# Up-projection by seven quarter products instead of eight, in three passes of 704 rows

## What was changed

The up-projection of a pair of column tiles (256 weight columns, a "unit"; 22 units) is a product of a 2 x 2 block of weights (512 x 128 each) with a 2 x 2 block of activations (512 channels x 352 rows each). In place of the eight block products, the Winograd form of Strassen's method makes seven products of sums of blocks and adds them up. The rows are cut into three passes of 704 instead of two of 1056. The weight sums S1 to S4 and the high and low parts of all seven weight operands are made once, in the project stage: the sums and low parts on GpSimd, the high parts on ScalarE, between its own pieces of work; SyncE loads the raw weights and stores each operand (512 KB) in DRAM. In the feed stage the seven operands of a unit are loaded into seven slots, and a slot is refilled for the other half of the iteration as soon as its product is done. Each pass makes the seven activation operands (four of them sums, T1 to T4) after its norm. TensorE chains four of the products in one PSUM bank, from which ScalarE copies the value after each (`take`); VectorE adds these to the two other banks (`join`), and the two taps follow. The memory keys (`mkT`) lend their place to the project stage: they are stored in DRAM at its start and loaded back at its end.

```diff
+LONG = 8448
+NP = 7
+HK = KC // 2
+NIT = FT // 2
+UNITS = 2 * NIT
+B11, T1, T2, B21, T3, T4, B22 = range(NP)
+A11, S1, S2, A12, S3, A22, S4 = range(NP)
+SPLIT_ORDER = (A11, S3, S1, A22, A12, S2, S4)
+SPLIT_SLOT = {A11: 1, S3: 0, S1: 2, A22: 0, A12: 1, S2: 3, S4: 2}
+SPLIT_USE = {A11: (2, 0), S3: (2, 0), S1: (2, 0), A22: (2, 1), A12: (2, 1), S2: (1, 0), S4: (2, 1)}
+SUM_ORDER = (S3, S1, S2, S4)
...
+        def units_of(pair):
+            if first(pair):
+                return [0]
+            return [3 * pair - 2 + w for w in range(3)]
+        def share(items, part, parts):
+            return items[len(items) * part // parts:len(items) * (part + 1) // parts]
...
+            def move(v, what):
+                if isinstance(what, int):
+                    r = SPLIT_SLOT[what]
+                    sp.wait_ge(split_lo, NP * v + SPLIT_ORDER.index(what) + 1)
+                    sp.dma_start(split_tile(t, v, what), split[:, r].rearrange("p a k n -> p (a k n)").bitcast(F32)).then_inc(split_stored[r], 16)
+                    return
+                quarters, sums, lows = what
+                sp.wait_ge(sums_made, 4 * v + sums)
+                sp.wait_ge(split_lo, NP * v + lows)
+                for q in quarters:
+                    load_quarter(v + 1, q)
+            MOVES = (A11, S3, S1, ((0, 1), 3, 1), A22, ((2,), 2, 4), A12, S2, S4, ((3,), 4, 5))
+            def moves(pair, part):
+                for v, what in share([(v, what) for v in units_of(pair) for what in MOVES], part, 4):
+                    if not (isinstance(what, tuple) and is_last(v, UNITS)):
+                        move(v, what)
             def load_next(n, u, T, i):
...
+            sp.dma_start(keep["mkT"][:, :, :, :].rearrange("p a h n -> p (a h n)").bitcast(F32), t["mkT"]).then_inc(keep["mkT_back"], 16)
...
+            def low(v, what):
+                pool.wait_ge(split_hi, NP * v + SPLIT_ORDER.index(what) + 1)
+                pool.tensor_tensor(split[:, SPLIT_SLOT[what], 1], split_source(what), split[:, SPLIT_SLOT[what], 0].bitcast(F32), ALU.subtract).then_inc(split_lo, 1)
+            def add_up(v, what, x, y, op):
+                split_free(pool, v, what)
+                pool.tensor_tensor(split[:, SPLIT_SLOT[what], 1].bitcast(F32), x, y, op).then_inc(sums_made, 1)
+            def unit(v):
+                pool.wait_ge(raw_in[0], 16 * (v + 1))
+                pool.wait_ge(raw_in[1], 16 * (v + 1))
+                add_up(v, S3, a11, a21, ALU.subtract)
+                low(v, A11)
+                pool.wait_ge(raw_in[2], 16 * (v + 1))
+                add_up(v, S1, a21, a22, ALU.add)
+                low(v, S3)
+                pool.wait_ge(sums_made, 4 * v + 2)
+                add_up(v, S2, split_source(S1), a11, ALU.subtract)
+                pool.wait_ge(sums_made, 4 * v + 3)
+                low(v, S1)
+                low(v, A22)
+                low(v, A12)
+                pool.wait_ge(raw_in[3], 16 * (v + 1))
+                add_up(v, S4, a12, split_source(S2), ALU.subtract)
+                pool.wait_ge(sums_made, 4 * v + 4)
+                low(v, S2)
+                low(v, S4)
+            unit(0)
+            with pool.Fori(1, UNITS) as v:
+                unit(v)
...
+            def split_high(v, what):
+                if what in QUARTER:
+                    act.wait_ge(raw_in[QUARTER[what]], 16 * (v + 1))
+                    split_free(act, v, what)
+                else:
+                    act.wait_ge(sums_made, 4 * v + SUM_ORDER.index(what) + 1)
+                act.activation(split[:, SPLIT_SLOT[what], 0], split_source(what), ACT.Copy).then_inc(split_hi, 1)
...
+                    if not first(n):
+                        pair, half = (i, 0) if u else (i - 1, 1)
+                        for v, what in share([(v, what) for v in units_of(pair) for what in SPLIT_ORDER], 4 * half + g, 8):
+                            split_high(v, what)
...
+PASSES = 3
+R = ROWS // PASSES
+SUB = R // 2
+LAST = SEQ - R * (PASSES - 1)
+EDGES = [(a, min(a + P, R)) for a in range(0, R, P)]
...
+            for slot in range(NP):
+                if slot >= 3:
+                    sp.wait_ge(product[(slot - 3) // 2], KC // 2)
+                sp.dma_start(up_w[:, slot].rearrange("p a k n -> p (a k n)").bitcast(F32), split_tile(t, 0, slot)).then_inc(up_loaded, 16)
+            sp.wait_ge(up_loaded, 16 * NP)
...
+def mix_tiles(up_w):
+    halves = [up_w[:, slot].rearrange("p a k n -> p (a k) n") for slot in range(3, 7)]
+    return halves[0::2], halves[1::2]
+def split_tile(t, unit, slot):
+    return t["w_split"][:, bass.ds(unit, 1)].rearrange("p v s n -> p (v s) n")[:, slot]
...
+            def load_slots(it, h, slots):
+                for slot in slots:
+                    if h:
+                        sp.wait_ge(made[0], NP * it + slot + 1)
+                    else:
+                        sp.wait_ge(made[1], NP * (it - 1) + slot + 1)
+                    sp.dma_start(up_w[:, slot].rearrange("p a k n -> p (a k n)").bitcast(F32), split_tile(t, it + NIT * h, slot)).then_inc(w_loaded[slot], 16)
...
+            def load(it):
+                load_down(it)
+                load_slots(it, 1, range(0, 5))
+                last = is_last(it, NIT)
+                if not last:
+                    load_slots(it + 1, 0, (0,))
+                load_slots(it, 1, (5, 6))
+                if not last:
+                    load_slots(it + 1, 0, range(1, NP))
...
+            def split_down(it):
                 pool.wait_ge(down_loaded, 16 * (it + 1))
...
+                if not first(it):
                     for u in range(2):
...
+                        pool.wait_ge(partial[u], it * (PARTIALS // 2))
+                pool.tensor_tensor(down_hi[:, :, :], raw_down[:, :, :], ones[:, 0:1].unsqueeze(1).broadcast_to([P, 2, D]), ALU.mult).then_inc(down_high, 1)
+                pool.wait_ge(down_high, it + 1)
+                pool.tensor_tensor(down_lo[:, :, :], raw_down[:, :, :], down_hi[:, :, :].bitcast(F32), ALU.subtract).then_inc(down_ready, 1)
...
+            def product(it, h, slot):
+                bank, begins = {A11: (BANK_A, True), S1: (BANK_C, True), S2: (BANK_A, False), A12: (BANK_E, True),
+                                S3: (BANK_A, False), A22: (BANK_A, False), S4: (BANK_C, False)}[slot]
+                if h or not first(it):
+                    pe.wait_ge(w_loaded[slot], 16 * (2 * it + h))
+                if first(it) and h == 0:
+                    pe.wait_ge(n_lo[slot], 1)
+                if first(it) and h == 1 and slot == A11:
                     pe.wait_ge(normed, KC)
...
+                if slot == A11 and not first(it):
+                    pe.wait_ge(taken[h], 4 * it)
+                if slot == S1 and not first(it):
+                    pe.wait_ge(joined[h], 3 * it)
+                if slot in (S2, S3, A22):
+                    pe.wait_ge(taken[h], 4 * it + {S2: 1, S3: 2, A22: 3}[slot])
+                if slot == S4:
+                    pe.wait_ge(joined[h], 3 * it + 2)
+                out = ps_u[:, h, bank, 0:SUB]
+                for k in range(HK):
+                    for n, (a, b) in enumerate(((0, nhi), (0, nlo), (1, nhi))):
+                        ins = pe.matmul(out, up_w[:, slot, a, k, :], b[:, slot, k, :], start=(begins and k == 0 and n == 0), stop=(k == HK - 1 and n == 2),
+                                        skip_group_check=True)
+                ins.then_inc(made[h], 1)
...
+            def body(it):
+                for slot in (A11, S1, S2, A12, S3):
+                    product(it, 0, slot)
+                product(it, 1, A11)
+                product(it, 0, A22)
+                product(it, 0, S4)
+                if not first(it):
+                    down(it - 1, range(0, PARTIALS - 1))
+                for slot in (S1, S2, A12, S3):
+                    product(it, 1, slot)
+                if not first(it):
+                    down(it - 1, range(PARTIALS - 1, PARTIALS))
+                product(it, 1, A22)
+                product(it, 1, S4)
...
+            def take(it, h, slot):
+                n = {A11: 0, S2: 1, S3: 2, A22: 3}[slot]
+                act.wait_ge(made[h], NP * it + slot + 1)
+                if n < 3:
+                    order = {0: 1, 1: 3, 2: 2}[n]
+                    if h:
+                        act.wait_ge(joined[0], 3 * it + order)
+                    elif not first(it):
+                        act.wait_ge(joined[1], 3 * (it - 1) + order)
+                    act.activation(sums[:, n, :], ps_u[:, h, BANK_A, 0:SUB], ACT.Copy).then_inc(taken[h], 1)
+                    return
+                if h:
+                    act.wait_ge(convolved[0], 2 * it + 1)
+                elif not first(it):
+                    act.wait_ge(convolved[1], 2 * (it - 1) + 1)
+                for lo, hi, shift in pieces(0, SUB):
+                    ins = act.activation(up[:, 1, lo + shift:hi + shift], ps_u[:, h, BANK_A, lo:hi], ACT.Copy)
```

(135 more changed lines are left out.)

418 lines of the change are left out of this document (200 added, 218 removed).

## The computation

```python
D_MODEL = 1024; SEQ = 2048; DEC_SEQ = 64; D_FF = 2816; CONV_W = 3
...
def out_and_ffn(x, a_pool, a_attn, a_mem, conv_hist, lw):
    h = x + jnp.concatenate([a_pool, a_attn, a_mem], axis=-1) @ lw['w_out']
    n = rms_norm(h, lw['norm2'])
    up = n @ lw['w_up']                       # (rows, 1024) @ (1024, 5632)
    T = up.shape[1]
    ext = jnp.concatenate([conv_hist, up], axis=1)
    c = lw['conv_b']
    for j in range(CONV_W):
        c = c + ext[:, j:j + T] * lw['conv_w'][j]
    g, val = jnp.split(c, 2, axis=-1)
    y = h + (jax.nn.silu(g) * val) @ lw['w_down']
    return y, ext[:, -(CONV_W - 1):]
```

## Baseline

| what | of the kernel before |
|---|---|
| median of three executions | 3260.57 us |
| span of the profiled execution | 3261.1 us |
| TensorE (PE) busy, of the span | 2991.8 us, 92% |
| VectorE (DVE) busy | 2006.0 us, 62% |
| ScalarE (ACT) busy | 1161.8 us, 36% |
| GpSimd (POOL) busy | 1275.2 us, 39% |
| products of the up-projection | 6336, 352 columns each |
| products of the down-projection | 3168, 352 columns each |
| bytes moved by DMA | 200.47 MB, mean 61 GB/s |

### Its profile

How to read it: one execution, slowest core, us unless ns; L and a number is a source line. 1 busy time by engine, 2 the same in 40 slices (tenths; PEclk the granted TensorE clock), 3 DMA queues, 4 the chain that set the end, 5 groups by cost and what they waited for, 6 DMA issues and landing times. The chain is left out here.

```text
span 3261.1 us, 49598 instructions
## 1 busy us (share of the span) xinstructions
PE 2991.8 (92%) x18794; PEld 2820.1 (86%) x18794; DVE 2006.0 (62%) x3899; ACT 1161.8 (36%) x2031; POOL 1275.2 (39%) x590
## 2 busy tenths in 40 slices
PE   7999995788899799898999999998888999999997
PEld 5888874677888689797999999998788999999996
DVE  5665663787777877405655666655127667666664
ACT  4333334776878676412221112221212211222112
POOL 0000003788899771245433343332145334433320
PEclk7999996999999899898999999999989999999998
DMA  4222225321211010321111111101331111111101
GB/s 170 89 86 86 86 97 154 87 62 38 56 38 49 11 49 16 107 85 56 62 39 39 39 49 53 51 26 53 113 98 39 39 39 44 59 51 39 39 13 55
DMA packets 166245, 200.47 MB, mean 61 GB/s; under 512 B 27967, under 2 KB 140900, under 8 KB 164068
## 3 DMA queue, kind: packets, MB, share of 16 engines
q1 hardware_dynamic: 165076, 198.81, 19.0%
q10 hardware_dynamic: 1040, 0.00, 0.0%
HBM read 153.53 MB, written 45.25 MB: 61 GB/s over the span
## 5 line engine op out<-in xcount | busy, mean ns | idle before, releaser
L1002 POOL TENSOR_TENSOR keep_long<-keep_long,keep_w 128x1024 f32<-128x1024 f32 (+10 forms) x160 | 268.5, 1689 | 631.1 <-ACT keep_long L1162 629.2
L1831 DVE SCALAR_TENSOR_TENSOR ffn_gv<-ffn_up,ffn_taps,ffn_gv 128x1056 f32<-128x1056 f32 (+2 forms) x264 | 415.1, 1586 | 157.4 <-ACT ffn_gv L1784 151.1
L1852 DVE TENSOR_TENSOR feed_hT<-feed_hT,ffn_ps_d 128x352 f32<-128x352 f32 x528 | 275.1, 521 | 329.1 <-PE ffn_ps_d L1737 329.1
L1724 PE MATMUL ffn_ps_u<-feed_nhi,feed_up_hi 128*128 128x352 f32 x2112 | 460.1, 326 | 15.5 <-DVE feed_nlo L1862 11.0
L1724 PE MATMUL ffn_ps_u<-feed_nhi,feed_up_lo 128*128 128x352 f32 x2112 | 456.6, 324 | 0.0
L1724 PE MATMUL ffn_ps_u<-feed_nlo,feed_up_hi 128*128 128x352 f32 x2112 | 456.4, 324 | 0.0
L1724 PEld LDWEIGHTS ffn_ps_u<-feed_nhi,feed_up_hi 128*128 128x128 f32 x2112 | 360.9, 190 | 19.0 <-DVE feed_nlo L1862 12.4
L1737 PE MATMUL ffn_ps_d<-ffn_a_hi,ffn_down_hi 128*128 128x352 f32 x1056 | 343.5, 325 | 23.7 <-DVE ffn_a_lo L1843 18.4
L1724 PEld LDWEIGHTS ffn_ps_u<-feed_nhi,feed_up_lo 128*128 128x128 f32 x2112 | 364.0, 188 | 0.0
L1724 PEld LDWEIGHTS ffn_ps_u<-feed_nlo,feed_up_hi 128*128 128x128 f32 x2112 | 360.2, 188 | 0.0
L1670 POOL TENSOR_TENSOR feed_up_hi<-feed_raw_up,feed_ones 128x1024 fp32r<-128x1024 f32 x82 | 171.3, 2089 | 471.6 <-PE ffn_ps_u L1724 447.7
(11 more groups left out here) (253 smaller groups left out, 5961.9 us busy)
## 6 DMA issues: line engine op xcount, KB each, us to landing
feed_raw_up<-in_w_up SPq DMA_DIRECT2D x44, 1024.0 KB, 4.9
scratch_sT<-keep_long SPq DMA_DIRECT2D x16, 1472.0 KB, 5.1
ffn_raw_down<-in_w_down SPq DMA_DIRECT2D x22, 1024.0 KB, 4.8
feed_nlo<-scratch_mixT SPq DMA_DIRECT2D x16, 528.0 KB, 6.4
keep_short<-in_x_prompt SPq DMA_DIRECT2D x16, 512.0 KB, 4.7
att_qa<-scratch_sT SPq DMA_DIRECT2D x16, 512.0 KB, 5.0
att_qb<-scratch_sT SPq DMA_DIRECT2D x32, 256.0 KB, 5.6
feed_raw_up<-in_w_out SPq DMA_DIRECT2D x16, 512.0 KB, 3.8
```

The costliest lines, as they stand in the source:

```text
L1002: ins = pool.tensor_tensor(at[:, h:h + 2], at[:, h:h + 2], weights, ALU.mult)
L1724: ins = pe.matmul(ps_u[:, half, s, 0:SUB], a[:, q, k, :], b[:, k, SUB * s:SUB * s + SUB], start=(k == 0 and n == 0), stop=(k == KC - 1 and ...
L1831: ins = dve.scalar_tensor_tensor(gv[:, half, lo:hi], up[:, lo + shift + j - 2:hi + shift + j - 2], taps[:, 2 * j + half, e:e + 1], gv[:, h ...
L1852: dve.tensor_tensor(at, at, ps_d[:, j % 2, 0:SUB], ALU.add).then_inc(partial_read[j % 2], 1)
```

## A guess before measuring

TensorE was taken to bound the kernel around the up-projection. From 3260.6 us, the feed stage nets -128 + 45 + 36 + 33 = -14 us and the project stage adds 60, giving about 3305 us, range 3210 to 3410 us.

## Timing with the edit

The kernel now needs 12.6% more time.

The changed kernel takes 3671.07 us (median of four executions, 3664.34 to 3675.32), the kernel before 3260.2 us beside it: a ratio of 1.1259, 95% interval 1.1243 to 1.1275. The profiled execution took 3664.34 us with a span of 3662.6 us. TensorE has 792 products fewer (18794 before, 18002 after), as the change meant, and the kernel is 411 us slower.

A forecast was written before the change was run, and what follows sets the result against it.

The forecast's parts named there:

- Seven products save 128 us: Up-projection: 5544 block products stand where 6336 stood, 792 x 0.162 = 128 us off the path that sets the end.
- The loop stalls about 1 us an iteration, +33 us: Feed loop: VectorE's joins, convolution and additions between two PSUM buffers stall 42.6 us iterations about 1 us x 33.
- the copy of 1396 ns: Feed loop: a tiny VectorE copy, 1396 ns at one place and 162 at another, taken for GpSimd's work beside it.
- The third pass costs 45 us: Crossing between passes: one more crossing, some 28 us of waits and 15 us of low clock, about +45 us.
- the sums of each pass 36 us: Start of each pass: four sums formed before later products can start, an estimated +12 us x 3 = +36 us.
- The project stage pays 60 us: Project stage: GpSimd's added 315 us of operations make VectorE wait and perhaps become the limit, with more queue traffic; +60 us.
- Nothing on the attention stage: Attention stage: no change in time was put on it.
- The way to the other side, 3213 us,: Whole kernel: weight preparation hides behind the project stage, loop runs 42.6 us without stalls; about 3213 us; faster given 0.28.

## Looking back

### Why the prediction was wrong

The prediction was 3305 us (3210 to 3410): slower, by 45 us. The direction was right, the size was not: the measured time is 3671 us, 411 us above the kernel before.

The main cause of the slowdown is GpSimd's element-wise work, which holds up VectorE at places where TensorE waits for VectorE. There a VectorE step that started beside a GpSimd instruction ended only after it: a step on 14 elements took 1.23 us in place of 0.17, a copy of four elements 3.30 us in place of 0.16, two taps 6.25 us in place of 1.94. In the project stage this GpSimd work is new. In the feed loop the split of the down weights is the one of before, which held the same copy for 3.30 us too, but TensorE's iteration of 69.6 us covered that, and the iteration of 42.6 us of products does not. With the split of the down weights alone cut down, the kernel took 3481 us in place of 3671; with GpSimd's weight sums and low parts alone cut down, 3593 us; with both and the stores of the operands cut down, 3321 us.

Point by point:

- *Seven products save 128 us.* 792 products fell away, and in the changed loop they still lie 0.16 us apart away from a wait. The term stands.
- *The loop stalls about 1 us an iteration, +33 us.* This step failed. An iteration took 50.2 us (51.3 in the last pass) in place of the 42.6 of its products: 11 x (50.25 + 50.2 + 51.3 - 3 x 42.6) is about 263 us, eight times the term. The prediction priced GpSimd's hold on VectorE in the project stage alone, although the copy of 1396 ns from which it read the hold stands in the feed loop. In the loop it counted joins, taps and additions, and did not ask when GpSimd's 8.2 us of down-weight split fall. They fall on the iteration boundary, where VectorE's last taps and join must be done before ScalarE can free the bank that TensorE's next products need. With the split cut to two columns an iteration took 43.8 us (45.2 in the last pass): about the microsecond of the forecast is what is left.
- *The third pass costs 45 us and the sums of each pass 36 us.* Together these came out near: the stage grew by 201 us, of which the loop is about 138 (33 iterations, 1669 us, in place of 22 of 69.6, 1531 us), so about 63 us are left for the crossings and sums, against 81. A crossing of the changed kernel has 25 us of waits (81.5 us of TensorE in 106.5), that of the kernel before 28. But the pass does more than cross. The kernel before with its rows cut into three passes of 704, and its eight products kept, took 3552 us, +289 us, nearly all of it in longer iterations (53.8 to 57.3 us in place of 46.4); counted in the same way, its extra crossing took only 13 us. Its timeline shows VectorE held by GpSimd, which splits every weight tile once more, while an iteration of TensorE is too short to cover it; no run took the split out of that kernel. The passes of the change are 96 us shorter than these, but they also have 792 products fewer, 128 us by the prediction's term. So, against the sums and joins that the change brings in, taking the up-weight split out of the loop shows no clear gain there, while its new place costs the project stage 197 us.
- *The project stage pays 60 us.* The mechanism was named, VectorE held by GpSimd, but the 60 us were put down without a sum behind them, and the term measured 197 us. VectorE went from 15.7 to 31.0 us a block, and its chain, not TensorE, set the block. And a second limit stood behind it: with GpSimd's operations cut down but the stores whole the stage gave back only 71 us, since ScalarE, in its order, waits for operand slots whose stores are not done (60.6 us of 300) and TensorE for ScalarE's copies. With the stores cut as well 163 of the 197 us came back. With the stores alone cut nothing did (3679 us). The last 34 us are not explained by a run; ScalarE's added high parts and the order of SyncE's queue are left as candidates.
- *Nothing on the attention stage.* It took 845.0 us in place of 844.4.
- *The way to the other side, 3213 us,* needed the preparation hidden behind the project stage and a loop without stalls. Even with GpSimd and the stores cut out of the way the kernel took 3321 us: 34 us stay in the project stage, and the passes are still 20 us longer than the two of before (1918 and 1898 us), so the crossings, the sums and the stalls that are left use up what the seven products save.

Added up, -128 + 263 + 63 in the passes, 197 in the project stage and 1 in attention make 396 of the 401 us between the two profiled executions.

That such a VectorE step ends only after the GpSimd instruction beside it is shown by the lengths above. The Trainium skill, in "SBUF — State Buffer", section "Who interferes with whom", names a mechanism: VectorE and GpSimd share a pair of ports, locked for a whole instruction, and a VectorE instruction with two inputs in SBUF contends with a GpSimd instruction that reads SBUF. The trace agrees: the steps with two SBUF inputs grew (0.17 to 1.23 us), while in the kernel before VectorE's addition of a PSUM bank to one SBUF tile took 0.52 us in the middle of a GpSimd operation of 2.40 us. The copy of four elements, which has one input, grew as well (0.16 to 3.30 us). The same section says that `tensor_reduce` does not contend on this chip; in the project stage it kept its mean of 1086 ns, though no run shows that GpSimd worked beside it there.

### What to carry to other kernels

Before moving work to an idle GpSimd, look at which VectorE instructions run at that time: here one on 14 elements cost about as much as the GpSimd instruction beside it, so a chain of small dependent steps is a bad neighbour. Busy shares do not show it, as the waiting counts as busy: in 300 us of the project stage VectorE was busy 248 us with 472 instructions, where it had been busy 189 us with 707. Long iterations of the limiting engine can hide such waits, as those of 69.6 us did here; whoever shortens them, by fewer rows or fewer products, must first cost the work per iteration that does not shrink with them. Cut one suspected limit at a time and then all together: here cutting the stores gave nothing back until GpSimd was out of the way.

### What the runs showed of the hardware

A VectorE instruction of 14 elements a row grew from 0.17 to 1.23 us where it started beside a GpSimd operation of 1.30 us: it ended just after that operation. A copy of four elements beside one of 3.60 us took 3.30 us. Additions from PSUM kept their 0.52 us beside GpSimd. The DMA engines carried 235 GB/s over 300 us of the project stage at a share of 0.68 in the changed kernel, and that was not the stage's first limit: at 122 GB/s, with the stores cut down, the stage took 636 us in place of 631. Behind a wait of 4.3 us of TensorE in the loop, products came 0.29 us apart at first in place of 0.16, and the loop's granted clock was 0.95 in place of 1.00.
